# Written-out task sequences, and half of one FFN tile's relu and square on VectorE

### What is the reference?

```python
h = modulate(rms_norm(x, norm1_g), shift1, scale1)      # x: (8, 2048, 1024)
proj = h @ w_in                                          # 1024 -> 3072
b_gate, c_gate, u, q, k, v = jnp.split(proj, IN_SPLITS, axis=-1)
y_conv = b_gate * causal_depthwise_conv(c_gate * u, conv_w)
q, k = rms_norm(q, q_norm_g), rms_norm(k, k_norm_g)      # 8 heads of 64
y_attn = stick_breaking_attention(q, k, v)               # causal
mix = concatenate([rms_norm(y_conv, conv_out_g), rms_norm(y_attn, attn_out_g)])
x = x + gate1 * (mix @ w_out)
h2 = modulate(rms_norm(x, norm2_g), shift2, scale2)
x = x + gate2 * (jnp.square(jax.nn.relu(h2 @ w_ff1)) @ w_ff2)   # 1024 -> 4096 -> 1024
```

### What does the change do?

`F1A`, the list of FFN groups of query tile 0 whose relu and square both run on ScalarE, goes from all eight groups of a step to the even four; for the odd ones VectorE takes a maximum with zero from PSUM into a buffer and multiplies that buffer by itself (the code for this is in the kernel before). `filler()`, `plan()` and the durations go. The three engines' task lists and the banks are strings, which `stream()` and `orders()` unfold: a letter names a kind of task, of which the next one is taken, a digit repeats it, and "-" and "." part the halves of a TensorE task. `NN_ACT` is empty, so no `NN` task moves to ScalarE.

```diff
 ON_ACT = ()
-F1A = (0, 1, 2, 3, 4, 5, 6, 7)
+F1A = (0, 2, 4, 6)
+NN_ACT = ()
...
+    if k == "NN":
+        return "A" if x[1] in NN_ACT else "D"
...
-def filler():
...
-def plan():
...
+PE_ORDER = (
+    "T3AT3AT2q3Aq2Aq2r2Br2BrBrBQBrBVB2VbV-b.abVabCTaT2bT3aT2bQaV-b.BbacaQ-ba.YbdaBbaVbQaSbC-a.bcaBbYaQ-b.V-a.baBbdQ-ab.aV-b.aBYbC-a.bQac-b.SabBQaYbdBbaQCaS"
...
+    ".bSad-b.cabOaObd-a.baSObOaObOaObOaObOaObOaObOaObSOYababAN2aN2bNaN2bNF-a.bFabFabF-ab.FbaFbaFbaFbabGbG2-ab.bG3abG2-ba.FbFbF2baFbF-a.FbFbabYaGbGabGabGbGa"
+    "bG2abGbaFbFbF2-ab.FbF-a.YbF2-b.abGbG2-b.aGabG-a.baG-b.abGbGbF-ab.FabF2bFabF2bFbaG-b.GaGbGaGb2Gb2O5GOGO5YO10YO26F8OF2G3FG2FGFGF2GF4G7F7G4F3G2F3G3F3GFG2"
...
+ACT_ORDER = (
...
+    "ulruFlruFlFurlurlurFuru2lurulrluruFu2lZurlFurF2ul2urulrulrluru3rlrulurFu2lruFluFruluFru2lulrlrlurlururu2lurlurFuFlurFu2lFurlurlrK4MZK2MKMKMN4KF2KF2N3F"
...
+DVE_ORDER = (
...
+    "vEvWDyCvWc2AcvsSvEWDCv2ScWYcvcDvEc3Cv2DSEvcOcvOvcSyEOvsO2KvO2vO2KOvOvOKvO3vOKYn2Sn2vNvNAvN2v2Fv4yFsFv2FpvzGpGzGv2pGzGvGvGvpvGzpFzFv2pvzFvFv3G2yvsYGvpG"
+    "zGpvGzvGvGpvzvpFzvFvpFzv2FpvYvzG3v3G2yv2pGvzpGzv2GpvzFvpFzv2F2pzv2pzv2Gv2G2OyGsGO4GO3GsOGO3YO10YO4n2O5nO2nOnO6N2nNONn2FO3F2O2NONF2NF2NFOGnFnG2n2GNF4N2"
...
+BANKS = (
+    "012345673560124735233636013407575765765765767675775667676757576776755755665757576576765765765756767675676767665657676756657676756565657565765767657575"
...
+def orders():
+
+    order = {}
+    for e, text in (("P", PE_ORDER), ("A", ACT_ORDER), ("D", DVE_ORDER)):
+        streams, order[e] = task_streams()[e], []
+        letters, half = stream(text), None
+        for n, ch in enumerate(letters):
+            if ch == "-":
                 continue
...
+            if ch == ".":
+                order[e].append(half)
+                continue
+            x = streams[ch].pop(0)
+            order[e].append(x)
+            if e == "P" and x[0] in HALVES and not apart(x):
+                half = streams[ch].pop(0)
+                if letters[n + 1:n + 2] != ["-"]:
+                    order[e].append(half)
...
-ORDER, BANK, FREE = plan()
+ORDER, BANK, FREE = orders()
```

More of the change, by code:

```diff
@@ L190 @@
[L190 to L206, removed]
@@ L209, in took @@
[L209 to L254, removed]
@@ L257 @@
[L257 to L261, removed]
 def pb_of(m):
@@ L279 @@
 PB_END = pb_of(NB - 1) + 1
[L282 to L289, removed]
 def evictor(g):
@@ new lines @@
+PE_ORDER = (
+    "T3AT3AT2q3Aq2Aq2r2Br2BrBrBQBrBVB2VbV-b.abVabCTaT2bT3aT2bQaV-b.BbacaQ-ba.YbdaBbaVbQaSbC-a.bcaBbYaQ-b.V-a.baBbdQ-ab.aV-b.aBYbC-a.bQac-b.SabBQaYbdBbaQCaS"
+    "baBc-b.aAC-b.aYbdT2abT3aTSbT2Q-ab.abBV-a.Q-ba.bAac-b.BabYVd-a.bQ-a.bC-a.bSaBbcaV-ba.Q-b.aYbdbBaVQ-a.bSaBCbcabQ-ab.daBbaC-b.aQbASaBbcaQ-b.aYbBdTaTbTSTA"
+    "TaT2bTQ-ab.aVBbaCbQ-a.bcabaVBbadbQ-a.YbAabVBabVabQabCabBcabASabQ-ab.d-a.BbaCbSaQbYaBcbCabQ-a.bdaBbcabQSababBdaCbaC-b.c-ab.abAaSbcabdabCaSYbcabd-ab.C-a"
+    ".bSad-b.cabOaObd-a.baSObOaObOaObOaObOaObOaObOaObSOYababAN2aN2bNaN2bNF-a.bFabFabF-ab.FbaFbaFbaFbabGbG2-ab.bG3abG2-ba.FbFbF2baFbF-a.FbFbabYaGbGabGabGbGa"
+    "bG2abGbaFbFbF2-ab.FbF-a.YbF2-b.abGbG2-b.aGabG-a.baG-b.abGbGbF-ab.FabF2bFabF2bFbaG-b.GaGbGaGb2Gb2O5GOGO5YO10YO26F8OF2G3FG2FGFGF2GF4G7F7G4F3G2F3G3F3GFG2"
+    "FG2F2G2FGF6GFG2FG3FGFGFGFGF3G2FGFGF2G4F3G4F2G3F3GFG2F2G2F3GF2GFGFGF2GFG5FGF3GF2GF3G4F2G3F3G2FG2FG10"
+)
@@ new lines @@
+ACT_ORDER = (
+    "X2RX2RT6QBQEQ2B2E2QBQEBEQ2B2E2RBuElurRlurlulrurlurlQulurBlruErQul2rBurElulrQurRul2rBurluElrQurlBuElRrurlQurlBurlulEruQlrBuQErulBrlEulQrurlBurElulrulru"
+    "lrulrulQrBuElrurlQurluBlEruZlrulrulrQurlBulrEurluQlurluBrElrQurBlEulrulRruQlRrBurlEurlQulrBuElruQrBluErlulrulruQlrBurlEulrulQrurlBulrEulruQlrulBrulruE"
+    "lruQlruBlruElruZlruQlrBurlEurlQurBluElrulruQlrBuElrulruQlrBuErlulrurlurlulrulrulrulrulrulrulrurlulrurlulrurlurlulrulrulruMlrulrulruMlruNlNruNlrNulrulr"
+    "ulruFlruFlFurlurlurFuru2lurulrluruFu2lZurlFurF2ul2urulrulrluru3rlrulurFu2lruFluFruluFru2lulrlrlurlururu2lurlurFuFlurFu2lFurlurlrK4MZK2MKMKMN4KF2KF2N3F"
+    "3NKMFKF2MFNF4N3F81"
+)
@@ new lines @@
+DVE_ORDER = (
+    "x4A2T2A2t4B4XBVXB2XVXxVx3vVvBCT8v3yVsvDcvBvYc2EyvBvXSsVvXCvDXvcYycvcBsVXv2EvByvVYxCvxvxsBSDcv2cYBvcEvBCSysvxvDcBAc2vYCvT2ET4Sv2T2Xv2BVysvAvDcYvXvcBcVE"
+    "v2CSv2XDyvcvVsYcBcEvVvBSXv2CDBc2vx2v2cxyEBvxCsASv2DBc2vYcvET2BSTvAT3vT2vVvBvCvDvcycVcvEBsvfvAYvVv2VvBCvDcvAcvBvScvyECsBv2YSDcvBCcvcvEvBDvW2cSW2v2cBvCc"
+    "vEvWDyCvWc2AcvsSvEWDCv2ScWYcvcDvEc3Cv2DSEvcOcvOvcSyEOvsO2KvO2vO2KOvOvOKvO3vOKYn2Sn2vNvNAvN2v2Fv4yFsFv2FpvzGpGzGv2pGzGvGvGvpvGzpFzFv2pvzFvFv3G2yvsYGvpG"
+    "zGpvGzvGvGpvzvpFzvFvpFzv2FpvYvzG3v3G2yv2pGvzpGzv2GpvzFvpFzv2F2pzv2pzv2Gv2G2OyGsGO4GO3GsOGO3YO10YO4n2O5nO2nOnO6N2nNONn2FO3F2O2NONF2NF2NFOGnFnG2n2GNF4N2"
+    "FGFNGF2G3F2G2F2G2FGF2GF5G3F2GF2G5F2GFGFG3F2GFG3F2GF7GFG3FG4F2G2F2GFG2F2GF2G3F2G2FGF2GFG2F5GFGFGF2G4F2GFG3FG2FG2FG3F3GFG3F4G3FGF2GF4G12"
+)
@@ new lines @@
+BANKS = (
+    "012345673560124735233636013407575765765765767675775667676757576776755755665757576576765765765756767675676767665657676756657676756565657565765767657575"
+    "676767656565766765757657576565756756756756756756757657657657657656755756756757656756756756757656756757657657657657656576576576575675671052367140536721"
+    "456073214560732145607321456073214560732141560732415607324156073241560732415607324156073247156302156473021564730215647302156473021601547326015473260154"
+    "7326015473260154732601426574267301542673015426730154267301542673015426730154267301"
+)
@@ new lines, in stream, with task_streams @@
+def stream(text):
+    out, n = [], 0
+    for ch in text + " ":
+        if ch.isdigit():
+            n = 10 * n + int(ch)
+            continue
+        out += out[-1:] * (n - 1)
+        n = 0
+        out.append(ch)
+    return out[:-1]
+def task_streams():
+    late = lambda t: [(t, h * 4 + m) for m in range(4) for h in range(2)]
+    projections = [(t, it) for t in range(1, 4) for t, it in late(t)]
+    first = [(0, m) for m in range(8)]
+    norms = [(t, kc) for t in range(4) for kc in range(8)]
+    blocks = [(t, b) for t in range(4) for b in range(4)]
+    pairs = [(t, p) for t in range(4) for p in range(2)]
+    values = [(0, 3 - b) for b in range(4)] + [(t, b) for t in range(1, 4) for b in range(4)]
+    steps = [(s, f) for s in range(16) for f in range(8)]
+    outs = [(s, tbi, fh) for s in range(16) for tbi in range(4) for fh in range(2)]
+    both = lambda kind, keys: [(kind,) + k + (h,) for k in keys for h in range(2)]
+    one = lambda kind, keys: [(kind,) + k for k in keys]
+    conv = lambda p: [(t, j, p) for t, j in blocks]
+    att = lambda kind, n: [(kind, m) for m in range(n)]
+    ada = [("A", ci) for ci in ADA_HEAD + ADA_MID]
+    paired = [n for n in range(NU) if UNITS[n][2] == 2]
+    pe = {"T": one("T", [k for k in norms if k[0] not in TURN1]), "A": ada, "q": [("Q", 0, m, 0) for m in range(7)], "r": [("Q", 0, m, 1) for m in range(7)],
+          "Q": both("Q", [(0, 7)] + projections), "B": one("QB", first + projections), "V": both("V", values), "C": both("C", conv(0)), "c": both("C", conv(1)), "d": both("C", conv(2)),
+          "S": one("SC", blocks), "Y": one("SA", blocks), "O": [("O", t, b, fh, p) for t, b in blocks for fh in range(2) for p in range(2)], "N": one("N", [k for k in norms if k[0] not in TURN2]),
+          "F": both("F1", steps), "G": both("F2", outs), "a": att("PA", NU), "b": att("PB", PB_END)}
+    act = {"X": one("X", [k for k in blocks if eng(("X",) + k) == "A"]), "R": one("XR", pairs), "T": [("T", 0, kc) for kc in (4, 5, 6, 7, 0, 1, 2, 3) if on_act(("T", 0, kc))], "Q": one("Q", first + projections),
+           "B": one("QB", first + projections), "E": one("QE", first + projections), "u": att("AU", NB), "l": att("AL", NU), "r": att("AR", NU), "Z": att("RS", 4),
+           "K": one("NS", [k for k in blocks if eng(("NS",) + k) == "A"]), "M": one("NR", pairs), "N": one("N", [k for k in norms if on_act(("N",) + k)]), "n": one("NN", [k for k in blocks if eng(("NN",) + k) == "A"]),
+           "F": one("F1", [k for k in steps if on_act(("F1",) + k) or eng(("F1",) + k) == "A"])}
+    dve = {"X": one("X", [k for k in blocks if eng(("X",) + k) == "D"]), "x": one("XN", blocks), "T": one("T", [k for k in norms if not on_act(("T",) + k) and k[0] not in TURN1]),
+           "t": one("TM", [k for k in norms if k[0] == 0 and k[1] > 3 or k[0] in TURN1]), "B": one("QB", first + projections), "V": one("V", values), "C": one("C", conv(0)), "D": one("C", conv(1)), "E": one("C", conv(2)),
+           "c": one("CT", [k + (n,) for k in blocks for n in range(3)]), "S": one("SC", blocks), "Y": one("SA", blocks), "A": ada, "f": [("AF",)], "W": att("W", 8),
+           "O": [("O", t, b, fh, p) for t, b in blocks for fh in range(2) for p in range(2)], "K": one("NS", [k for k in blocks if eng(("NS",) + k) == "D"]), "n": one("NN", [k for k in blocks if eng(("NN",) + k) == "D"]),
+           "N": one("N", [k for k in norms if not on_act(("N",) + k)]), "F": one("F1", [k for k in steps if eng(("F1",) + k) == "D"]), "G": one("F2", outs),
```

(42 more changed lines are left out.)

393 lines of the change are left out of this document (removed).

### Where does the old version spend its time?

How to read it: one execution, slowest core, us unless ns; L and a number is a source line. 1 busy time by engine, 2 the same in 40 slices (tenths; PEclk the granted TensorE clock), 3 DMA queues, 4 the chain that set the end, 5 groups by cost and what they waited for, 6 DMA issues and landing times.

```text
span 979.4 us, 18356 instructions; the slowest of 8 cores (977.0 to 979.4 us)
## 1 busy us (share of the span) xinstructions
PE 918.7 (94%) x4984; PEld 400.6 (41%) x4984; DVE 683.3 (70%) x1017; ACT 554.7 (57%) x797; POOL 29.5 (3%) x56
## 2 busy tenths in 40 slices
PE   1489999999999999999999999989999999999998
PEld 1234444444444434333333334434444444444443
DVE  1158968777757898938798989976655566665557
ACT  4068889998898987996878872452121111111110
POOL 4000000000000000000000000000000000000000
PEclk9699999999999999999999999999999999999999
DMA  9998202200632176067756556259055052200013
GB/s 180 162 210 189 87 2 45 44 1 16 138 83 48 53 176 117 2 98 127 127 82 101 83 119 215 81 93 163 11 87 86 1 87 39 49 1 1 37 65 158
DMA packets 30238, 84.80 MB, mean 87 GB/s; under 512 B 14784, under 2 KB 16448, under 8 KB 24512
## 3 DMA queue, kind: packets, MB, share of 16 engines
q0 software_dynamic: 7488, 50.33, 31.7%
q1 hardware_dynamic: 22656, 33.28, 11.4%
HBM read 118.73 MB, written 8.39 MB: 130 GB/s over the span
## 4 chain that ended last, share of the span: by engine, by line
PE 83%; DMA 4%; DVE 4%; issue 4%; ACT 3%; POOL 0%; DVEq 0%; ACTq 0%; SPq 0%; another core or an unknown queue 0%; POOLq 0%
PE ps L1225 22%; PE ps L1240 22%; PE ps L1161 8%; PE ps L1205 5%; PE ps L1131 5%; PE ps L1257 4%; PE ps L1294 4%; DMA arena<-w_in 4%; PE ps L1251 4%; PE ps L1275 3%; PE ps L1148 2%; PE ps L1298 1%; ACT arena L1442 1%; ACT arena L1435 1%; PE ps L1191 1%
## 5 line engine op out<-in xcount | busy, mean ns | idle before, releaser
L1225 PE MATMUL ps<-arena 128*128 128x512 bf16 x1024 | 229.7, 381 | 3.1 <-DVE arena L1605 2.5
L1240 PE MATMUL ps<-arena 128*128 128x512 bf16 x1024 | 228.1, 379 | 2.5 <-ACT arena L1401 2.5
L1662 DVE TENSOR_TENSOR arena<-arena 128x1024 bf16<-128x1024 f32 (+3 forms) x160 | 167.9, 1060 | 55.4 <-ACT arena L1442 54.3
L1408 ACT ACTIVATE arena<-ps 128x512 f32<-128x512 f32 x96 | 57.2, 596 | 241.3 <-PE ps L1225 240.1
L1422 ACT ACTIVATE arena<-ps 128x1024 f32<-128x1024 f32 (+3 forms) x160 | 143.6, 898 | 31.9 <-PE ps L1298 23.4
L1225 PEld LDWEIGHTS ps<-arena 128*128 128x128 bf16 x1024 | 98.8, 98 | 124.4 <-issue 11.0
L1240 PEld LDWEIGHTS ps<-arena 128*128 128x128 bf16 x1024 | 98.2, 98 | 121.9 <-issue 7.9
L1442 ACT ACTIVATE arena<-ps 128x1024 f32<-128x1024 f32 (+3 forms) x142 | 124.8, 879 | 23.2 <-PE ps L1257 22.5
L1435 ACT ACTIVATE arena<-arena 128x1024 bf16<-128x1024 f32 (+3 forms) x142 | 129.9, 917 | 10.9 <-DVE arena L1654 6.3
L1622 DVE TENSOR_TENSOR arena<-arena 128x512 bf16<-128x512 f32 x96 | 66.3, 691 | 94.3 <-ACT arena L1408 94.3
L1629 DVE TENSOR_TENSOR arena<-ps,arena 128x512 f32<-128x512 f32 x128 | 88.3, 690 | 24.8 <-PE ps L1240 20.8
(11 more groups left out here) (97 smaller groups left out, 692.9 us busy)
## 6 DMA issues: line engine op xcount, KB each, us to landing
arena<-w_ff POOLq DMA_DIRECT2D x28, 1024.0 KB, 16.0
arena<-w_ada POOLq DMA_DIRECT2D x12, 1024.0 KB, 10.3
arena<-x SPq DMA_DIRECT2D x16, 512.0 KB, 7.0
out<-arena SPq DMA_DIRECT2D x15, 512.0 KB, 2.6
arena<-x SPq DMA_DIRECT2D x3, 2048.0 KB, 9.8
arena<-w_in POOLq DMA_DIRECT2D x4, 1024.0 KB, 57.3
arena<-w_out SPq DMA_DIRECT2D x8, 512.0 KB, 4.4
arena<-w_in POOLq DMA_DIRECT2D x4, 512.0 KB, 29.8
```

Source lines behind the costliest of these rows:

```text
L1225: last = pe.matmul(bank(BANK[g]), lhsT=ring[base + h][:, kc % 4, ffc * 128:(ffc + 1) * 128], rhs=h2T[t][:, kc, :], start=kc == 0, stop=kc ...
L1240: last = pe.matmul(bank(BANK[g]), lhsT=gT[s % 2][:, ffc, tbi * 128:(tbi + 1) * 128], rhs=ring[base + 2 + h][:, ffc % 4, fh * 512:(fh + 1) ...
L1662: dve.tensor_tensor(out=a_v[A_SLOT[m]][:, :, qlo:512], in0=u_v[U_AT[m]][:, :, qlo:512], in1=r_v[R_AT[n]][:, :, qlo:512], op=ALU.mult).then ...
```

### How fast was the old version?

| what | value |
|---|---|
| time, median of 3 runs | 982.16 us (979.63 to 982.75) |
| the profiled execution: its time, its span | 980.91 us, 979.4 us |
| spans of the 8 cores | 977.0 to 979.4 us |
| TensorE (PE) busy | 918.7 us, 94% |
| VectorE (DVE) busy | 683.3 us, 70% |
| ScalarE (ACT) busy | 554.7 us, 57% |
| chain that ended last | PE 83%, DMA 4%, DVE 4%, issue 4%, ACT 3% |
| TensorE busy, 0 to 50 us | 17.2 of 50 us |
| TensorE busy, 50 to 700 us | 626.2 of 650 us |
| TensorE busy, 700 to 979.4 us | 275.3 of 279.4 us |

### Did it help?

Run time went down by 0.99%.

The changed kernel takes 971.93 us (971.13 to 972.99, 4 runs) against 982.16 us: 10.2 us less, a ratio of 0.9901 with a 95% interval of 0.9881 to 0.9922. Its profiled execution took 972.99 us, with a span of 971.4 us on the slowest core.

A forecast was written before the change was run, and what follows sets the result against it. The prediction took TensorE to bound the kernel, with 24 us of pauses from 50 to 700 us to win from. 6 to 8 us won, less about 2 us for VectorE's fuller queue, gave 5 us: 977 us, range 967 to 988.

The forecast's parts named there:

- the sum: Whole kernel: 6 to 8 us of pauses go, less about 2 us for VectorE's fuller queue: 5 us won.
- TensorE bounds the kernel, and only its pauses before 700 us can be won: Whole kernel: TensorE busy 918.7 of 979.4 us, hardly pausing from 700 us on, so a new order wins only earlier.
- A quarter to a third of 24 us of pauses goes, 6 to 8 us: From 50 to 700 us: TensorE pauses for 24 us; 6 to 8 us of this goes, nearly all before 580 us.
- The first 50 us cannot be shortened much: Kernel start: the first 50 us wait for loads and the first normalisation, which no task order shortens much.
- The split: About 410 to 580 us: sixteen groups take 19 us off ScalarE, add 22 us to VectorE; alone buys 2 to 3 us.
- the 101 that ten groups would have made: From 450 to 550 us: ten of the sixteen moved groups would bring VectorE from 87 us busy of 100 to 101.
- 2 us for VectorE's fuller queue: Deduction of about 2 us from the pauses won, because VectorE gets more work.
- The way to the other side: From 410 to 580 us: VectorE becomes the limit, TensorE waits, some 10 us more, 992 us; slower overall had 0.24.

### Why the prediction came out right, and where it missed

The time, 971.9 us, lies in the forecast range of 967 to 988 us and on the forecast side; the forecast itself, 977 us, had half of the gain. That it lies this near is in part luck. The cores now end between 962.4 and 971.4 us (977.0 to 979.4 before), and the late ones set the time. On a late core the new order won about 15 us, twice what the sum had, and costs that the sum did not have took 7 us of that again.

**TensorE bounds the kernel, and only its pauses before 700 us can be won.** This held, but for the end. From 50 to 700 us TensorE is busy for 637.3 us on the fastest core and 635.6 on one of the late ones, where it was 626.2. Where the FFN runs alone, the same work takes 180.9 us in both kernels, up to the last step, which became longer (below).

**A quarter to a third of 24 us of pauses goes, 6 to 8 us.** This is the term that was mis-sized. By the same busy times 9 to 11 us of pauses went. Compared at equal amounts of matmul work done, the new lists win 7.7 us ahead of the output projections, 3.9 us from behind them to the last attention steps and 1.6 to 3.3 us at the attention's end. The last of these lies at about 640 us, where the forecast had nearly all before 580: TensorE's wait for the second FFN tile's normalised rows went from 2.5 to 0.9 us. The main cause of the measured gain is the order ahead of the FFN (with the PSUM banks that go with it), which changes no work at all: with the new lists up to the first FFN group alone, and no split, the kernel took 978.7 us against 983.7, although its slowest cores lose some 5 us again to a load that lands late. With the new lists from there on alone, split included, it took 981.1, so the rest of the gain is theirs.

**The first 50 us cannot be shortened much.** From the first matmul up to the first 1% of the matmul work the kernel took 30.7 to 33.3 us instead of 33.1 to 34.6; 1 to 2 us that the forecast had not counted.

**The split, half of one FFN tile's relu and square moved to VectorE, buys 2 to 3 us by itself, if the groups are spread into VectorE's quieter stretches.** With the split alone and the scheduler's lists the kernel got slower by 0.29%, some 3 us. With the new lists VectorE was busy for 37.5 instead of 29.3 us from 400 to 450 us, a quieter stretch, and for 95.9 of 100 from 450 to 550 us, not for the 101 that ten groups would have made; the stretch beside the last attention tile became 3.1 us shorter. So the condition was right, and the size only together with the lists: with the new lists and all groups on ScalarE the kernel took 986.5 us against 982.1 before, because TensorE then waited 10 us for ScalarE's squares. (ScalarE's list was filled up by hand there, so part of that loss may be the hand's.) The sum took off 2 us for VectorE's fuller queue; in this stretch it came only as 1.4 us of TensorE's waits for VectorE's products, as VectorE had been waiting 20.7 us for ScalarE ahead of its attention products and now waited 10.6.

**What the sum did not have.** Two costs that the faster order makes for itself. First, the load of the residual, the 2 MB of the input that the first output projections are added to, which starts when VectorE has scaled the last output weight, at 353 us in both kernels. TensorE reaches the first output projection 11 us earlier, at 366 instead of 377 us, and the FFN's first weights are now loaded right beside it (that they delay it was not tested by itself). On the late cores VectorE stood up to 4.5 us, TensorE up to 4.0 us with the clock down to 0.50 behind it, and some 5 us were lost. With each of the four blocks waited for by itself the kernel took 968.8 us, a ratio of 0.9850 instead of 0.9901. Second, VectorE comes to the end with a backlog. Its last evictions of the FFN's second matmul follow each other without a gap, it ends 3.3 us behind TensorE instead of 1.7, and the last 6% of the matmul work with the stores takes 63.1 us instead of 61.2; it took 63 us in every kernel with the new lists for the later part, and 61 in those with the old ones. For a late core it adds up: 1 at the start, 7.7 ahead of the output projections, 3.9 and 2.5 later, less 4.7 for the load, 0.8 at the turn-over to the other FFN tiles and 1.9 at the end, make 7.7 us; the slowest spans of the two profiled executions, 979.4 and 971.4 us, differ by 8.0.

**The way to the other side**, VectorE as the limit from 410 to 580 us and some 992 us, did not come about with the new lists, although VectorE reached 96% of 450 to 550 us. With the split alone and the scheduler's lists it came in small: TensorE waited 2.4 us for VectorE's products, and the stretch beside the last attention tile grew by 1.5 to 3.2 us.

### What carries over to other kernels?

When an order is made faster ahead of some point, list the loads whose issue hangs on an event that does not move; their margin shrinks by what was won. Here 16 us of slack (landed 363.0, needed 378.9) became minus 3 (landed 370.9, needed 368.0), and a semaphore for each block gave about 5 us back. A share of work moved between engines and the lists tuned to it are one change: the moved share with the list scheduler's lists (986.3 us against 983.7), and the new lists with the share moved back by hand (986.5 against 982.1), were both slower here than neither.

Two kernels with different orders are best compared by the time at which the same amount of matmul work is done. Where stretches repeat to 0.1 us over the cores, a gain of 3 us in 980 can be placed, and a loss on some cores alone stands out.

### What did the runs show of the hardware that was not expected?

VectorE at 96% busy over 100 us was no limit: from 410 to 580 us TensorE waited 1.4 us for its products. A pause of TensorE of 2.7 us cost about as much again in the slow clock behind it: the stretch took 35.0 us instead of 29.3, with a mean granted clock of 0.83 from 370 to 390 us. On the cores of the same execution where TensorE paused 1.8 us or less the clock stayed at 1.00 and the pause cost little more than itself (31.0 us for the stretch behind a pause of 1.4). The length of the pause does not settle it alone: in the kernel with the new lists ahead of the FFN only, core 3 paused 2.9 us at the same place, and its clock stayed at 1.00 from 370 to 390 us.
